# A hybrid decoder layer in float32: order of products, copies and splits of the first two chunks at the head of its feed-forward stage

### Which function is being tuned?

```python
mix = jnp.concatenate([o_sb, o_hg], axis=-1) @ w_out
h = h + mix
u2 = rmsnorm(h, norm2_g)
ffn = (jax.nn.silu(u2 @ w_gate) * (u2 @ w_up)) @ w_down
return h + ffn
```

### Which lines change?

The products of chunks 0 and 1 get another order: P6(0) ahead of P3(0), P4(0) ahead of P3(1) and P7(1). The copies out of PSUM, the splits of token sums, the sigmoids and the weighings stand at other places in the lists of ScalarE and VectorE. P1(0) and P1(1) wait for the addition to h that reads bank 6, and P2(0) and P2(1) for that of their own bank, where P1 waited for all sixteen additions.

```diff
@@ -133,8 +133,8 @@
 
 
 CHUNKS_GU = 2 * FG
-PRODUCTS = [("P1", 0), ("P2", 0), ("P1", 1), ("P2", 1), ("P5", 0), ("P5", 1), ("P3", 0), ("P3", 1), ("P6", 0),
-            ("P6", 1), ("P7", 0), ("P7", 1), ("P4", 0)]
+PRODUCTS = [("P1", 0), ("P2", 0), ("P1", 1), ("P2", 1), ("P5", 0), ("P5", 1), ("P6", 0), ("P3", 0), ("P7", 0),
+            ("P6", 1), ("P4", 0), ("P3", 1), ("P7", 1)]
 for _n in range(2, CHUNKS_GU):
     PRODUCTS += [("P1", _n), ("P4", _n - 1)] + [("P3", _n - 1)] * (_n > 2) + \
         [("P5", _n), ("P6", _n), ("P2", _n), ("P7", _n)]
@@ -1543,29 +1543,29 @@
                 high(7)
                 high_t1(3)
                 block_high(10)
-                block_high(11)
                 for t in range(3):
                     high_t(Y12, t3_hi, t3_sum, t3_high, t)
                 hold_p1(1)
-                block_high(12)
                 high_t(Y11, t2_hi, t2_sum, t2_high, 3)
                 high_t(Y12, t3_hi, t3_sum, t3_high, 3)
+                hold_p5(0)
+                block_high(11)
+                block_high(12)
+                hold_p5(1)
                 act.wait_ge(t2_done.sem, t2_done.done(UNIT))
                 act.wait_ge(t4_sum.sem, t4_sum.done(UNIT))
                 for t in range(4):
                     high_t(Y22, t4_hi, t4_sum, t4_high, t)
-                hold_p5(0)
-                hold_p5(1)
-                block_high(13)
+                hold_u2(0)
                 act.wait_ge(t4_done.sem, t4_done.done(UNIT))
                 gate_sigmoid(0, 0)
-                hold_u2(0)
+                gate_sigmoid(0, 3)
+                block_high(13)
                 hold_u2(1)
+                gate_sigmoid(0, 2)
+                gate_sigmoid(0, 1)
                 block_high(14)
-                gate_sigmoid(0, 3)
-                gate_sigmoid(0, 1)
                 block_high(15)
-                gate_sigmoid(0, 2)
                 block_high(16)
                 block_high(17)
 
@@ -1872,26 +1872,27 @@
                 low_t1(3)
                 token_sums(3)
                 block_low(10)
-                block_low(11)
+                low_t(Y11, t2_hi, t2_lo, t2_high, t2_done, 3)
+                c11(1)
                 for t in range(3):
                     low_t(Y12, t3_hi, t3_lo, t3_high, t3_done, t)
+                low_t(Y12, t3_hi, t3_lo, t3_high, t3_done, 3)
+                block_low(11)
                 block_low(12)
-                low_t(Y11, t2_hi, t2_lo, t2_high, t2_done, 3)
-                low_t(Y12, t3_hi, t3_lo, t3_high, t3_done, 3)
-                c11(1)
                 for t in range(4):
                     low_t(Y22, t4_hi, t4_lo, t4_high, t4_done, t)
-                c22(0)
-                c12(0)
-                block_low(13)
-                block_low(14)
-                weight_sums(2)
                 weigh_f(0, 0)
                 weigh_f(1, 0)
+                c22(0)
+                block_low(13)
                 weigh_f(0, 3)
+                c12(0)
+                first_sums(2)
+                second_sum(2)
+                weigh_f(0, 2)
+                block_low(14)
                 weigh_f(0, 1)
                 block_low(15)
-                weigh_f(0, 2)
                 block_low(16)
 
                 def f_low(q):
@@ -2053,7 +2054,7 @@
                         pe.wait_ge(weighed[2].sem, weighed[2].done(n - 1))
                     else:
                         pe.wait_ge(y_low.sem, y_low.done(2 * UNIT))
-                        pe.wait_ge(o_add.sem, o_add.done(2 * TT))
+                        pe.wait_ge(o_add.sem, o_add.done(ADD_NO[6, 1] + 1))
                     product("P1", n, True)
 
                 def p2(n):
@@ -2061,6 +2062,7 @@
                         pe.wait_ge(c11_done.sem, c11_done.done(n - 1))
                     else:
                         pe.wait_ge(y_low.sem, y_low.done(2 * UNIT))
+                        pe.wait_ge(o_add.sem, o_add.done(ADD_NO[7, n] + 1))
                     product("P2", n, True)
 
                 def p3(n):
@@ -2104,13 +2106,13 @@
                 p2(1)
                 p5(0)
                 p5(1)
+                p6(0)
                 p3(0)
+                p7(0)
+                p6(1)
+                p4(0)
                 p3(1)
-                p6(0)
-                p6(1)
-                p7(0)
                 p7(1)
-                p4(0)
                 for n in range(2, CHUNKS_GU):
                     p1(n)
                     p4(n - 1)
```

### Where does the old version spend its time?

One profiled execution on the slowest core, in us unless ns is written; L12 is line 12 of the kernel. 1 busy time (PEld: TensorE's weight loads), 2 busy tenths in 40 slices (PEclk: granted clock), 3 DMA queues, 4 the chain that ended last, 5 costly groups with the idle time before them and its releaser, 6 DMA issues.

```text
span 1379.7 us, 23039 instructions
## 1 busy us (share of the span) xinstructions
PE 1319.8 (96%) x9428; PEld 1089.1 (79%) x9428; DVE 821.6 (60%) x1349; ACT 549.9 (40%) x1024; POOL 24.8 (2%) x56
## 2 busy tenths in 40 slices
PE   5999999999999999879989999999999999999997
PEld 5888989898666767568877888888888888888886
DVE  5376867763678565864784666565565656335413
ACT  6422332321576555843463333333333335224311
POOL 4000000000000000010000000000000000000000
PEclk8999999999999999999999999999999999999999
DMA  6211111011001000043121222222222139616501
GB/s 200 62 32 32 32 31 32 32 32 32 2 32 33 2 32 2 32 165 133 54 72 59 92 84 84 79 67 92 92 92 92 64 116 357 211 61 236 214 24 61
DMA packets 77497, 112.19 MB, mean 81 GB/s; under 512 B 3776, under 2 KB 52928, under 8 KB 77392
## 3 DMA queue, kind: packets, MB, share of 16 engines
q1 hardware_dynamic: 74528, 100.74, 21.8%
q0 software_dynamic: 2864, 9.97, 2.0%
HBM read 90.78 MB, written 19.92 MB: 80 GB/s over the span
## 4 chain that ended last, share of the span: by engine, by line
PE 91%; ACT 3%; DVE 3%; issue 2%; DMA 1%; ACTq 0%; DVEq 0%; POOLq 0%
PE ps L2044 10%; PE ps L2047 10%; PE ps L2046 10%; PE ps L331 9%; PE ps L333 8%; PE ps L332 8%; PE ps L2130 6%; PE ps L2131 6%; PE ps L2129 6%; PE ps L1020 3%; PE ps L983 2%; PE ps L343 2%; PE ps L624 2%; PE ps L344 2%; PE ps L345 2%
## 5 line engine op out<-in xcount | busy, mean ns | idle before, releaser
L331 PE MATMUL ps<-a_hi,w_hi 128*128 128x352 f32 (+2 forms) x576 | 208.1, 361 | 7.6 <-DVE a_lo L451 3.1
L332 PE MATMUL ps<-a_lo,w_hi 128*128 128x352 f32 (+2 forms) x576 | 200.5, 348 | 0.0
L333 PE MATMUL ps<-a_hi,w_lo 128*128 128x352 f32 (+2 forms) x576 | 200.3, 348 | 0.0
L331 PEld LDWEIGHTS ps<-a_hi,w_hi 128*128 128x128 f32 x576 | 109.5, 190 | 20.3 <-DVE a_lo L451 3.5
L333 PEld LDWEIGHTS ps<-a_hi,w_lo 128*128 128x128 f32 x576 | 109.4, 190 | 8.4
L2044 PE MATMUL ps<-a_hi,w_hi 128*128 128x512 f32 x280 | 110.6, 395 | 5.0 <-DVE h_res L1811 3.0
L332 PEld LDWEIGHTS ps<-a_lo,w_hi 128*128 128x128 f32 x576 | 109.6, 190 | 7.2
L2129 PE MATMUL ps<-a_hi,w_hi 128*128 128x512 f32 x288 | 112.0, 389 | 0.0
L2130 PE MATMUL ps<-a_lo,w_hi 128*128 128x512 f32 x288 | 112.0, 389 | 0.0
L2131 PE MATMUL ps<-a_hi,w_lo 128*128 128x512 f32 x288 | 112.0, 389 | 0.0
L2047 PE MATMUL ps<-a_hi,w_lo 128*128 128x512 f32 x280 | 110.3, 394 | 0.0
(11 more groups left out here) (294 smaller groups left out, 2597.9 us busy)
## 6 DMA issues: line engine op xcount, KB each, us to landing
w_raw<-in_w_in_dram SPq DMA_DIRECT2D x24, 512.0 KB
w_raw<-in_w_gate_dram SPq DMA_DIRECT2D x11, 1024.0 KB, 5.6
h_res<-in_w_up_dram SPq DMA_DIRECT2D x11, 1024.0 KB, 5.3
f_spill<-h_res SPq DMA_DIRECT2D x44, 256.0 KB, 2.0
h_res<-in_w_down_dram SPq DMA_DIRECT2D x22, 512.0 KB, 5.5
w_raw<-f_spill SPq DMA_DIRECT2D x30, 256.0 KB, 4.2
w_raw<-in_w_down_dram SPq DMA_DIRECT2D x11, 512.0 KB, 5.1
h_norm<-in_w_down_dram SPq DMA_DIRECT2D x11, 512.0 KB, 5.2
```

What stands on the lines that cost most here:

```text
L331: nc.tensor.matmul(psum, wh, ah, start=k == 0, stop=False)
L332: nc.tensor.matmul(psum, wh, al, start=False, stop=False)
L333: last = nc.tensor.matmul(psum, wl, ah, start=False, stop=k == KT - 1)
```

### How long did it take before?

| | us |
|---|---|
| median of 3 runs | 1379.91 |
| lowest, highest | 1379.37, 1380.94 |
| the profiled execution's own time | 1381.45 |
| its span | 1379.7 |
| TensorE (PE) busy, share of the span | 1319.8, 96% |
| VectorE (DVE) busy, share | 821.6, 60% |
| ScalarE (ACT) busy, share | 549.9, 40% |
| mean granted TensorE clock, of full speed | 0.985 |

### What was predicted before the run?

The prediction took TensorE to bound the kernel behind the feed-forward head. Stops of 6.7 us plus 4 us of slow clock gave 10.7 us, less 0.5 us for a short new wait: 1369.7 us, range 1368.6 to 1373.6.

### What happened to the run time?

Change in run time: -0.79%.

| | before, us | after, us |
|---|---|---|
| median of 4 runs | 1380.43 | 1369.69 |
| lowest, highest | 1379.37, 1380.98 | 1367.87, 1370.35 |
| ratio, 95% interval | | 0.9921 [0.9904, 0.9938] |
| the profiled execution's own time | 1381.45 | 1367.87 |
| its span | 1379.7 | 1366.1 |

What follows compares the result with a forecast made beforehand.

Steps and rivals of the forecast that it cites:

- TensorE bounds the kernel behind the head, so what the head gains arrives whole: From the feed-forward head to the end of the down projection TensorE shows no idle time; head gains reach the end whole.
- Three stops of 1.68, 1.98 and 3.0 us go: TensorE's waits ahead of P1(0), P3(0) and P1(2), in that order, vanish; together 6.7 us.
- The slow clock behind two stops: Behind the stops ahead of P3(0) and P1(2), matmuls come every 0.43 us, not 0.23; 2 us each, 4 us in all.
- The sum, 6.7 + 4, less 0.5 for a new wait: At the head, stops of 6.7 us plus slow clock of 4 us make 10.7 us; 0.5 us left for a short wait.
- What feeds P5(0) moves forward with the eighth transposes: Everything feeding P5(0), whose last split ran at 713.69 us, hangs on the eighth transposes and moves forward with them.
- The three terms as independent savings: The stops ahead of P1(0), P3(0) and P1(2), 1.68, 1.98 and 3.0 us, were simply added, together 6.7 us.
- P6(0) in P3(0)'s place, and P5 copied ahead of the t4 splits: P6(0), its t2 halves split earlier, and the earlier P5 copy remove the 1.98 us stop ahead of P3(0).
- P4(0) gets two products behind it: Ahead of P1(2), two products behind P4(0) give 5.4 us for sigmoid and weighing; the 3.0 us stop goes.
- The way to slower, new stops at P7(0) and P4(0): Waits for hold_u2(0) and c22(0): three 3 us stops, 2 us slow clock each, 15 us for 10.7, 1384 us; slower 0.04.

### Why the prediction of the time was right, and which of its steps were not

The main cause: the change takes away all three stops of TensorE at the head of the feed-forward stage, and the slow clock that followed two of them. From the seventh transposes of the normed rows to P6(2) (product P6 of chunk 2) the trace has 61.47 us before and 50.76 us after, 10.71 us, and the medians differ by 10.74 us (1380.43 to 1369.69).

The forecast was 1369.7 us, and that it met the median to a hundredth is luck. It allowed a gain of 10.2 us from 1379.91 us, the median of three runs; the gain was 0.5 us larger, and with a fourth run the median before stands 0.5 us higher. The medians are also no finer than about 2 us, as the ratio's interval says.

- **TensorE bounds the kernel behind the head, so what the head gains arrives whole.** Right: TensorE was busy for all 370 us from 760 to 1130 us before and after, and from P6(2) to the end of the span the two profiles took 622.27 and 622.25 us. So the stretch's 10.71 us arrived whole.
- **Three stops of 1.68, 1.98 and 3.0 us go.** Right: none is left. With the single wait for all sixteen additions put back, 1.69 us returned ahead of P1(0) and the stretch grew by 2.0 us. With the last products, sigmoids and weighings in the old order, 3.00 us returned ahead of P1(2). With P3(0) first again, and the P5 copies and the splits in their old places, a stop returned ahead of P3(0), of 3.30 us.
- **The slow clock behind two stops, put at 2 us each.** The mechanism was right, the size a little too large: P3(0) and P1(2) took 4.41 and 4.45 us for 2.72, so 1.7 us each, 3.4 and not 4, since about eight matmuls of each came at the slow rate and not ten (the timeline below has the starts). It hangs on the stop: without the stops the granted clock stayed at 1.00, and with the last products, sigmoids and weighings in the old order it fell again, to 0.93 and 0.72 in the two stretches of 10 us that hold the stop and what follows it. The Trainium skill (TensorE: Matmul & The Clock Gate, Part 1, "Wait — 56ns, not 53.3ns?") gives 426.7 ns from start to start of 512-column matmuls at 1.2 GHz and 215.7 ns at 2.4 GHz. The trace agrees on the slow level (0.43 us) and has 0.227 us (2.72 us for twelve) on the fast one, where the measurement decides.
- **The sum, 6.7 + 4, less 0.5 for a new wait.** Its terms erred in ways that cancelled. The waits count 6.66 us and the slow clock 3.4; the remaining 0.6 us of the 10.71 lie at the edges of the stops, where the matmul after a stop was followed by the next in 0.31 us and not in 0.23, and where the idle time is counted only from a matmul's modelled end. No new wait came.
- **What feeds P5(0) moves forward with the eighth transposes.** This step failed. Against the seventh transposes, P5(0) began 1.95 us earlier but its last split ran only 0.6 us earlier, because VectorE's list was full: all it could give up was the wait ahead of c11(0), 1.02 us before, of which 0.39 stayed as a wait for ScalarE's copy of P1(0). The split ended 0.3 us ahead of P5(0), where it had 1.65 us of room before. It held by little, and nothing in the forecast said so.
- **The three terms as independent savings.** This was not stated but assumed, and it is wrong. The kernel before with nothing changed but the waits of P1 and P2, each for the addition of its own bank, took 1379.77 us, 0.9997 [0.9989, 1.0006]: the stop ahead of P3(0) grew from 1.98 to 3.30 us, since the copy of P5(0) behind the t4 splits hung on the same full list of VectorE. The 1.7 us ahead of P1(0) are only gained because the copies and splits were moved too. The sum came out right because the change does all parts at once.
- **P6(0) in P3(0)'s place, and P5 copied ahead of the t4 splits.** Named together; the second is enough. With P3(0) first and the copies and splits early, in an order without P7(0) right behind P6(0), the kernel took 1368.6 us with no stop.
- **P4(0) gets two products behind it.** Right, but only part of the matter: with P4(0) alone moved back to the end, the stop ahead of P1(2) was 1.5 us for the old 3.0 and the stretch grew by 2.4 us (1371.78 us). With the last products, the sigmoids and the weighings all in the old order it grew by 6.1 us (1375.0 us).
- **The way to slower, new stops at P7(0) and P4(0).** It did not come about. The copy of P6(0) began at 719.57 us, right behind the t4 splits, and had ended by 720.17; P7(0), which needs it, began at 722.09. The addition c22(0) that P4(0) needs had ended by 725.70, and P4(0) began at 727.53. So both had about 2 us of room.

The first matmuls of P3(0), P3(1), P1(2) and P4(1) in TensorE's timeline of the kernel before; the starts give the 4.41 and 4.45 us:

```profile
723.60 0.47 PE L2044 MATMUL ps<-a_hi,w_hi 128*128 128x512 f32 x1 [1.98 <-issue]
...
728.01 0.40 PE L2044 MATMUL ps<-a_hi,w_hi 128*128 128x512 f32 x1
...
747.51 0.50 PE L2044 MATMUL ps<-a_hi,w_hi 128*128 128x512 f32 x1 [3.00 <-DVE h_res L1811]
...
751.96 0.39 PE L2044 MATMUL ps<-t_hi,w_hi 128*128 128x512 f32 x1
```

VectorE's wait ahead of c11(0), in the timeline of the kernel before:

```profile
709.90 0.69 DVE L1783 TENSOR_TENSOR h_norm<-h_norm,ps 128x512 f32<-128x512 f32 x1 [1.02 <-PE ps L2047]
```

and of the kernel after:

```profile
706.41 0.69 DVE L1783 TENSOR_TENSOR h_norm<-h_norm,ps 128x512 f32<-128x512 f32 x1 [0.39 <-ACT h_norm L1442]
```

P5(0)'s first matmul in TensorE's timeline of the kernel before, 20.07 us behind the start of the seventh transposes:

```profile
716.03 0.39 PE L2044 MATMUL ps<-a_hi,w_hi 128*128 128x512 f32 x1
```

and of the kernel after, 18.12 us behind it:

```profile
711.21 0.39 PE L2045 MATMUL ps<-a_hi,w_hi 128*128 128x512 f32 x1
```

### What carries over to other kernels?

Where one engine bounds the kernel, add up its stops and the slow clock behind them, and look for each stop's last releaser: often it is not the work itself but what stands ahead of it in another engine's list. Removing the first of several stops can lengthen the next when that one's releaser hangs on a full list of another engine: ask for each term of a sum whether what ends the next wait moves forward too (here it moved 0.6 us of 1.95). A product whose result the next stage waits for should have other products behind it, and its sigmoid and weighing should stand first in their lists: with the lists alone, 2.4 us of the 6.1 us were still lost.

### What did the runs show of the hardware?

In this stage every stop of 1.98, 3.00 and 3.30 us was followed by a fall of the granted clock to its lower level (1.2 GHz, 0.43 us a matmul); the stops of 0.41, 0.73, 1.48, 1.68 and 1.69 us were followed by none. No kernel here had a stop between 1.69 and 1.98 us. What a fall costs does not follow the stop's length: behind a stop of 3.00 us ahead of P1(2) it cost 1.7 us in the kernel before and 2.95 us with the last products, sigmoids and weighings put back in the changed kernel, and behind one of 3.30 us ahead of P3(0) again 1.7 us. In the costly case the first matmul after the stop was already slow (0.59 us to the next, then 0.43); in the others the first two or three came at 0.23 to 0.34 us, and about eight slow ones followed. Why the fall came earlier there was not tried.
